# Attention by pairs of heads: half-row score products, values as the stationary operand, and an output that is transposed as it is made

### What does this kernel compute?

```python
def _attn_latent(h, w_qkv, sink, w_out, ck, cv, row, col):
    ...
    s_loc = jnp.where(valid, jnp.einsum('bkgnqd,bknjd->bkgnqj', qb, kw), -jnp.inf)
    s_ctx = jnp.einsum('bkgnqd,bkcd->bkgnqc', qb, ckf)
    ...
    p = jax.nn.softmax(jnp.concatenate([s_ctx, s_loc, s_sink], axis=-1), axis=-1)
    o = (jnp.einsum('bkgnqc,bkcd->bkgnqd', p[..., :lc], cvf)
         + jnp.einsum('bkgnqj,bknjd->bkgnqd', p[..., lc:lc + 3 * QBLOCK], vw))
    o = o.reshape(b, HC, n, HD)
    return _merge(o).astype(h.dtype) @ w_out
```

### What was edited?

The loop goes by pairs of heads, one with queries in rows 0 to 63 and one in rows 64 to 127. The two heads' score products each use only their half of the rows, and are issued in turn. In the product with the values, the 64 columns of values are stationary and the transposed weights (128 columns) move; the two heads of a pair write PSUM partitions 0 to 63 and 64 to 127 and are issued in turn, so the output comes out transposed. The 40 transposes at the end, and ScalarE's copies of them, are gone. The reciprocals of the sums are now needed along the columns: for each group of 8 heads, 8 small products (reciprocals broadcast as stationary operand, times the identity) spread them, VectorE copies them out of PSUM and multiplies. Score and exponential buffers are four instead of three, the PSUM banks for transposes are two instead of three. The order of heads in the output changes, so the rows of the output weights are loaded in that order, in four DMAs instead of one. The waits on keys and queries share one semaphore.

```diff
-    u += [("yT", 1, k, part) for k in range(KT) for part in range(2)]
...
-        PB = HTF[:, 0:1536].rearrange("p (b c) -> p b c", b=3)
-        PTB = HTF[:, 1536:3072].rearrange("p (b c) -> p b c", b=3)
+        PB = HTF[:, 0:2048].rearrange("p (b c) -> p b c", b=4)
+        PTB = HTF[:, 2048:4096].rearrange("p (b c) -> p b c", b=4)
         STEPS = TILES * HC
-        NM = HTF[:, 3072:3072 + STEPS]
-        RS = HTF[:, 3200:3200 + STEPS]
-        ES = HTF[:, 3328:3328 + STEPS]
-
-
-        MASKS = HTF[:, 3456:3456 + 8 * P // 2].bitcast(mybir.dt.bfloat16)
+        NM = HTF[:, 4096:4096 + STEPS]
+        RS = HTF[:, 4192:4192 + STEPS]
+        ES = HTF[:, 4288:4288 + STEPS]
+
+
+        MASKS = HTF[:, 4384:4384 + 8 * P // 2].bitcast(mybir.dt.bfloat16)
 
         BEFORE, AFTER, LAST = P, 3 * P, 5 * P
+
+        def head_of(n):
+
+            p, side = divmod(n % HC, 2)
+            a, i = divmod(p, 4)
+            return 8 * a + 4 + (i ^ 1) if side else 8 * a + i
 
...
         def dmas_of(item):
-            return {"mod": 2, "moe": 3}.get(item[0], 1) if item != ("in", "gates") else 2
+            if item == ("in", "gates") or item[0:2] == ("wout", 1):
+                return 2 if item[0] == "in" else 4
+            return {"mod": 2, "moe": 3}.get(item[0], 1)
 
...
+                elif kind == "wout" and item[1] == 0:
+                    _, l, c = item
+                    w = ins["w_out_even"][0].rearrange("(k p) n -> p k n", p=P)
+                    sp.dma_start(slot_cols(n, KT, 512), w[:, :, c * 512:(c + 1) * 512]).then_inc(a, 16)
                 elif kind == "wout":
                     _, l, c = item
-                    w = (ins["w_out_even"], ins["w_out_odd"])[l][0].rearrange("(k p) n -> p k n", p=P)
-                    sp.dma_start(slot_cols(n, KT, 512), w[:, :, c * 512:(c + 1) * 512]).then_inc(a, 16)
+                    w = ins["w_out_odd"][0].rearrange("(b s i d) n -> s d b i n", b=2, s=2, i=4)
+                    for side in range(2):
+                        for b in range(2):
+                            sp.dma_start(slot_cols(n, KT, 512)[HD * side:HD * side + HD, 4 * b:4 * b + 4],
+                                         w[side, :, b, :, c * 512:(c + 1) * 512]).then_inc(a, 16)
 
...
             def exponentials(n):
 
                 w = P * len(key_tiles(n // HC)[1])
+                m = HC * (n // HC) + head_of(n)
                 act.wait_ge(max_ready, n + 1)
-                if n >= 3:
-                    act.wait_ge(pt_done, n - 2)
-                act.activation(PB[:, n % 3, 0:w], PS[:, n % 3, 0:w], ACT.Exp, bias=NM[:, n:n + 1],
-                               accum_out=RS[:, n:n + 1]).then_inc(p_ready, 1)
+                if n >= 4:
+                    act.wait_ge(pt_done, n - 3)
+                act.activation(PB[:, n % 4, 0:w], PS[:, n % 4, 0:w], ACT.Exp, bias=NM[:, m:m + 1],
+                               accum_out=RS[:, m:m + 1]).then_inc(p_ready, 1)
 
             def take_transposed(n):
                 w = P * len(key_tiles(n // HC)[1])
                 act.wait_ge(pt_done, n + 1)
-                if n >= 3:
-                    act.wait_ge(pv_done, n - 2)
-                act.activation(PTB[:, n % 3, 0:w], PS[:, 3 + n % 3, 0:w], ACT.Copy).then_inc(pt_out, 1)
-
-            for n in range(STEPS + 2):
-                if n < STEPS:
-                    exponentials(n)
-                if n >= 2:
-                    take_transposed(n - 2)
-                if n % 8 == 1 and n > 8:
-                    g = (n - 8) // 8
-                    act.wait_ge(sink_arg, g + 1)
-                    act.activation(ES[:, 8 * g:8 * g + 8], ES[:, 8 * g:8 * g + 8], ACT.Exp).then_inc(sink_exp, 1)
-            for k in range(KT):
-                for part, (a, e) in enumerate(((0, 512), (512, T))):
-                    b = take(("yT", 1, k, part))
-                    act.activation(HT[:, k, a:e], b[:, 0:e - a], ACT.Copy).then_inc(unit_out, 1)
+                if n >= 4:
+                    act.wait_ge(pv_done, n - 3)
+                act.activation(PTB[:, n % 4, 0:w], PS[:, 4 + n % 2, 0:w], ACT.Copy).then_inc(pt_out, 1)
+
+            for p in range(STEPS // 2 + 1):
+                if p < STEPS // 2:
+                    exponentials(2 * p)
+                    exponentials(2 * p + 1)
+                    if p % 4 == 3:
+                        g = p // 4
+                        act.wait_ge(sink_arg, g + 1)
+                        act.activation(ES[:, 8 * g:8 * g + 8], ES[:, 8 * g:8 * g + 8], ACT.Exp).then_inc(sink_exp, 1)
+                if p >= 1:
+                    take_transposed(2 * p - 2)
+                    take_transposed(2 * p - 1)
             for t in range(TILES):
                 out_tile(1, t)
...
-            def normalise(g):
+            def shares(g):
 
                 c = slice(8 * g, 8 * g + 8)
                 dve.wait_ge(sink_exp, g + 1)
+                dve.wait_ge(p_ready, 8 * g + 8)
+                done(tt(ES[:, c], ES[:, c], RS[:, c], ALU.add))
+                done(dve.reciprocal(ES[:, c], ES[:, c]), shares_ready)
+
+            def heads_out(g):
+
+                t, b = divmod(g, 2)
+                o = QTT[:, 4 * b:4 * b + 4, t * P:(t + 1) * P]
+                dve.wait_ge(shares_spread, g + 1)
+                done(dve.tensor_copy(o, by_head(PS[:, 7 - g % 2, :])))
                 dve.wait_ge(pv_done, 8 * g + 8)
-                done(tt(ES[:, c], ES[:, c], RS[:, c], ALU.add))
-                done(dve.reciprocal(ES[:, c], ES[:, c]))
-                o = QR[:, g // 2, 512 * (g % 2):512 * (g % 2) + 512].rearrange("p (h i) -> p h i", h=8)
-                done(tt(o, PS[:, 6 + g % 2, :].rearrange("p (h i) -> p h i", h=8),
-                        ES[:, c].unsqueeze(2).to_broadcast([P, 8, HD]), ALU.mult), o_ready)
-
-            for n in range(STEPS):
-                h = n % HC
+                done(tt(o, by_head(PS[:, 6 + g % 2, :]), o, ALU.mult), o_ready)
+
+            def row_max(n):
+                h = head_of(n)
+                m = HC * (n // HC) + h
                 w = P * len(key_tiles(n // HC)[1])
                 dve.wait_ge(s_done, n + 1)
-                done(dve.tensor_reduce(NM[:, n:n + 1], PS[:, n % 3, 0:w], AX.X, ALU.max))
-                done(ts(NM[:, n:n + 1], NM[:, n:n + 1], SINK[:, h:h + 1], -1.0, ALU.max, ALU.mult), max_ready)
-                if n % 8 == 7:
-                    done(tt(ES[:, n - 7:n + 1], SINK[:, h - 7:h + 1], NM[:, n - 7:n + 1], ALU.add), sink_arg)
-                if n % 8 == 5 and n > 8:
-                    normalise((n - 8) // 8)
-            normalise(STEPS // 8 - 1)
+                done(dve.tensor_reduce(NM[:, m:m + 1], PS[:, n % 4, 0:w], AX.X, ALU.max))
+                done(ts(NM[:, m:m + 1], NM[:, m:m + 1], SINK[:, h:h + 1], -1.0, ALU.max, ALU.mult), max_ready)
+
+            for p in range(STEPS // 2 + 2):
+                if p < STEPS // 2:
+                    row_max(2 * p)
+                    row_max(2 * p + 1)
+                    if p % 4 == 3:
+                        g = p // 4
+                        c = slice(8 * g, 8 * g + 8)
+                        done(tt(ES[:, c], SINK[:, 8 * (g % 2):8 * (g % 2) + 8], NM[:, c], ALU.add), sink_arg)
+                if p >= 4 and p % 4 == 0:
+                    shares(p // 4 - 1)
+                if p >= 5 and p % 4 == 1:
+                    heads_out(p // 4 - 1)
...
-            def y_transposes(l, head):
-                for k in range(KT):
-                    for part, tiles in enumerate((range(4), range(4, 5))):
-                        b = begin(("yT", l, k, part))
-                        for j, t in enumerate(tiles):
-                            i = pe.transpose(b[:, j * P:(j + 1) * P], head(k, t), ident)
-                        i.then_inc(unit_done, 1)
-                out_of(("yT", l, KT - 1, 1))
-
             def out_tile(l, t):
                 for n in range(2):
                     w, _ = weights(("wout", l, n))
                     b = begin(("out", l, n, t))
                     for k in range(KT):
-                        i = pe.matmul(b, HT[:, k, t * P:(t + 1) * P], w[:, k, :], start=(k == 0), stop=(k == KT - 1))
+                        i = pe.matmul(b, (HT, QTT)[l][:, k, t * P:(t + 1) * P], w[:, k, :], start=(k == 0), stop=(k == KT - 1))
                     i.then_inc(unit_done, 1)
...
-            def scores(n):
-
-                t, h = n // HC, n % HC
+            def scores(p):
+
+                t = 2 * p // HC
                 local, cols = key_tiles(t)
-                b = PS[:, n % 3, :]
-                q = QTT[:, h // 2, t * P:(t + 1) * P]
-                kk = KTT[h % 2][:, h // 4, :]
-                if n >= 3:
-                    pe.wait_ge(p_ready, n - 2)
+                runs = [cols] if cols[-1] - cols[0] == len(cols) - 1 else [local, [TILES]]
+                if p >= 2:
+                    pe.wait_ge(p_ready, 2 * p - 2)
                 if t:
```

(91 more changed lines are left out.)

### What did one profiled run look like?

The page is one execution under the profiler, slowest core; times in us unless marked ns, Lnnn a source line. Parts: engine busy times, 40 slices in busy tenths (PEclk is TensorE's granted clock), DMA queues, the critical chain, the costliest instruction groups (busy, mean ns, idle before and its releaser), DMA issues. The chain is left out here.

```text
span 1898.5 us, 19923 instructions
## 1 busy us (share of the span) xinstructions
PE 1615.5 (85%) x7254; PEld 1009.3 (53%) x7263; DVE 652.7 (34%) x1298; ACT 468.3 (25%) x1033; POOL 249.1 (13%) x334
## 2 busy tenths in 40 slices
PE   2899999999899897994999927998999995999960
PEld 0565796566478785353444413336887463444430
DVE  0101256326434356536111123123444755111117
ACT  1311101123354451121111104115555110111111
POOL 2000110000045432003101031000000003111102
PEclk9899878999999998996999967997999986999995
DMA  9222400242110004437799857442001153899945
GB/s 297 92 89 95 183 1 1 89 136 75 59 46 23 1 1 164 147 114 276 275 319 331 323 128 223 156 148 74 1 1 73 61 188 100 284 336 330 340 170 144
DMA packets 127523, 279.72 MB, mean 147 GB/s; under 512 B 19328, under 2 KB 21588, under 8 KB 127308
## 3 DMA queue, kind: packets, MB, share of 16 engines
q1 hardware_dynamic: 111660, 222.16, 33.5%
q0 software_dynamic: 14528, 52.21, 8.7%
q10 hardware_dynamic: 1248, 4.19, 0.6%
HBM read 245.70 MB, written 32.84 MB: 147 GB/s over the span
## 5 line engine op out<-in xcount | busy, mean ns | idle before, releaser
L2547 PE MATMUL PS<-SLOTS,Z 128*128 128x512 f32 x576 | 264.0, 613 | 26.0 <-DMA SLOTS<-in_w_down 21.6
L2547 PEld LDWEIGHTS PS<-SLOTS,Z 128*128 128x128 f32 x576 | 110.0, 196 | 159.8 <-issue 158.2
L2137 PE MATMUL PS<-HT,SLOTS 128*128 128x320 f32 x640 | 174.7, 434 | 0.0
L2137 PEld LDWEIGHTS PS<-HT,SLOTS 128*128 128x128 f32 x640 | 120.9, 190 | 51.8 <-issue 2.6
L2478 PE MATMUL PS<-SLOTS,HT 128*128 128x512 f32 x320 | 141.4, 600 | 1.3 <-ACT HT L1461 1.3
L2566 PE MATMUL PS<-SLOTS,Z 128*128 128x512 f32 x288 | 130.1, 595 | 4.4 <-DVE Z L1943 4.4
L2147 PE MATMUL PS<-SLOTS,HT 128*128 128x512 f32 x240 | 108.7, 611 | 4.2 <-issue 4.2
L2621 PE MATMUL PS<-SLOTS,HT 128*128 128x512 f32 x240 | 109.1, 610 | 0.9 <-DMA SLOTS<-in_w_qkv_odd 0.9
L1939 DVE TENSOR_TENSOR Z<-Z,PS 128x256 f32<-128x256 f32 x36 | 15.2, 421 | 263.1 <-ACT Z L1344 263.1
L2478 PEld LDWEIGHTS PS<-SLOTS,HT 128*128 128x128 f32 x320 | 60.6, 192 | 74.8 <-issue 73.3
L2566 PEld LDWEIGHTS PS<-SLOTS,Z 128*128 128x128 f32 x288 | 52.2, 191 | 57.4 <-issue 54.1
(11 more groups left out here) (408 smaller groups left out, 2399.9 us busy)
## 6 DMA issues: line engine op xcount, KB each, us to landing
SLOTS<-in_w_mod SPq DMA_DIRECT2D x24, 2048.0 KB
SLOTS<-in_w_gate SPq DMA_DIRECT2D x36, 1024.0 KB
SLOTS<-in_w_up SPq DMA_DIRECT2D x36, 1024.0 KB
SLOTS<-in_w_down SPq DMA_DIRECT2D x36, 1024.0 KB
expert_rows<-Z SPq DMA_DIRECT2D x36, 512.0 KB, 12.5
SLOTS<-in_w_in_even SPq DMA_DIRECT2D x8, 2048.0 KB
SLOTS<-in_w_qkv_odd SPq DMA_DIRECT2D x3, 2048.0 KB
h_rows<-Z POOLq DMA_DIRECT2D x10, 512.0 KB, 11.3
```

What stands on the lines that cost most here:

```text
L2137: i = pe.matmul(b[:, 0:320], w[:, k, m * P:(m + 1) * P], HT[:, k, 320 * h:320 * h + 320], start=(k == 0), stop=(k == KT - 1))
L2547: x = pe.matmul(PS[:, 2 + u, :].rearrange("p (m c) -> p m c", m=2), XGT[:, u, k, :], w[:, :, k, :], start=(k == 0), stop=(k == KT - 1))
```

### How long did it take before?

| what | value |
|---|---|
| time, median of 3 runs | 1895.87 us (1895.73 to 1896.87) |
| the profiled execution | 1900.35 us, span 1898.5 us |
| TensorE busy over the span | 1615.5 us, 85% |
| attention steps, 1306 to 1462 us | TensorE busy 153.8 of 156 us, VectorE 73.1 us, ScalarE 83.6 us |
| granted TensorE clock, 1306 to 1326 us (tile 0) | 0.50 |
| granted TensorE clock, 1326 to 1350 us | 0.92 |
| granted TensorE clock, 1350 to 1462 us | 1.00 |
| ScalarE's exponential over 128x512, mean of one | 688 ns |
| VectorE's row maximum over 128x512, mean of one | 692 ns |
| VectorE's 128x512 product of output and reciprocals, mean of one | 691 ns |

### What was expected?

TensorE was taken to bound the attention, busy 153.8 of 156 us. Gain 44 us less cost 25 us, called about 20 us and a little more if switching is cheap, gave 1873 us, range 1848 to 1900.

### Faster or slower?

The kernel now needs 1.8% less time.

The kernel after the change takes 1864.17 us (median of 4, 1861.29 to 1866.09), the kernel before 1896.37 us (median of 4, 1895.73 to 1900.87). The ratio is 0.9823, 95% interval 0.9800 to 0.9846: 32 us faster. The forecast was 1873 us, 1848 to 1900.

The account below looks back on a forecast made before the run.

Parts of the forecast that it names:

- The overlap itself: Score and value products: two heads' half-array products run at once, taken as likely; a pair needs 3.0 us of TensorE, not 4.72.
- Changing between whole and half array: TensorE in the attention: switching between whole array, half rows and half columns adds an estimated 8 us.
- The chain through VectorE and ScalarE: Attention steps: two maxima, two exponentials and two copies of 588 ns, two transpose banks, give about 3.35 us a pair.
- The spreading: Per group of heads: 80 products add about 9 us, VectorE's extra 0.69 us copy holding up row maxima about 8.
- The dropped transposes: End of the attention: the 40 output transposes with their copies go, saving 7.3 us, all on the path.
- The way to be slower: Attention: half-array products run one after another, steps gain nothing, time about 1912 us; chance of slower 0.15.

### Why was the prediction right, and where its terms were off?

**The cause.** The kernel became faster because the products of two heads run at the same time, each in its half of TensorE's array. With both kinds of overlap taken away (scores over all rows again, the two heads' value products one head after the other in the same half) and all else of the change kept, the attention stage, from its first score product to the first product of the projection, took 168.6 us; with the change it takes 136.2 us, and before the change it took 168.0 us. So the overlap is worth 32.4 us, net of the gaps that the half-row products bring, and the rest of the change (no output transposes, spreading products, another pipeline) comes out at about nothing. Tile 0 ran at different clocks in the three; without it the overlap is worth 33.4 us and the rest of the change costs 4. The overlap of the scores alone is worth 8.0 us net of its own gaps (the kernel with scores over all rows had a stage of 144.2 us), or 9.7 without tile 0; the rest is that of the value products.

**The overlap itself** was assumed, since nothing in the old trace had it, and given the larger chance. That was right, and so was its size on the array: scores and values of a pair were to take 0.87 and 0.84 us for two heads, and less gaps of 0.20 and 0.19 us they do. In blocks of products by themselves 16 half-column products issued in turn took 1.89 us, 16 whole ones 3.77. The pair was to take 3.0 us of TensorE and takes 3.66, where two steps took 4.72.

**Changing between whole and half array** was put at 8 us for the whole attention, a figure that came from no row. It is 0.11 to 0.20 us at each of four places in a pair of heads, 0.66 us in all, some 10 us for the 16 pairs of tiles 2 and 3 alone. In blocks of products with no other engine at work each change cost 0.15 us (half columns) and 0.17 us (half rows). The Trainium skill, TensorEngine Tiling (Array Packing), section Tiling Modes, says that a change of tiling mode, and not of tile alone, drains the engine; it gives no price. The blocks agree: products in turn between two halves show no gap, those between whole and half do.

**The chain through VectorE and ScalarE** was to set the pace at 3.35 us a pair. It doesn't: in tiles 2 and 3 TensorE is busy 61.27 of 61.40 us and its transposes wait for no copy. Outside them transposes did wait for ScalarE's copies, the longest at the end of tile 0 (1.06 us) and at the end of the stage (1.28 us). With TensorE at 3.66 us a pair it couldn't have, so whether 3.35 us is the chain's length is not shown. This error and the one before it nearly cancel, by luck: 3.35 us and a fortieth of the 8 us for the changes make 3.55 us a pair, against 3.66 measured.

**The spreading** was charged twice, 9 us for its 80 products and 8 us for VectorE's extra copy holding up the row maxima. The kernel with both left out had a stage 8.3 us shorter. VectorE works 36.7 of 61.4 us in tiles 2 and 3, so 0.69 us every four pairs goes into its idle time. This term, 17 us forecast and 8 measured, is the step of the sum that failed most. The sum, 44 us gained less 25 added, makes 19 us; the forecast of 1873 us took off 23, and the stage gave 31.8. Some 9 of the 13 us between the sum and the stage are this term.

**The dropped transposes** were put at 7.3 us, all on the path. From the last mask product to the first product of the projection the old kernel took 14.4 us and the new one takes 8.6. That fits, though the two stretches don't hold quite the same work.

**Not in the forecast:** in the old kernel's three-key tiles (1 and 4) about every other step took 1.99 us instead of 1.76, since the values of a step waited 0.2 us for ScalarE's copy of its transposed weights. In the new order, by pairs, the values wait for no copy in these tiles. What that is worth by itself was not tried. The two rows are weight loads of value products from the timeline of the kernel before, in tile 4, where a step has six of them; the second waited:

```profile
1442.11 0.75 PEld L2690 LDWEIGHTS PS<-Z,HT 128*128 128x128 f32 x6
...
1444.10 0.74 PEld L2690 LDWEIGHTS PS<-Z,HT 128*128 128x128 f32 x6 [0.20 <-ACT HT L1447]
```

**The way to be slower** was the loss of the overlap, with 1912 us. The condition was the right one, the price too high by some 16 us: without overlap the stage is as long as before (168.6 against 168.0 us), not longer. The spreading, 8 us instead of 17, is some 9 of these 16 us; that the waits just named are most of the rest is argued, not shown.

**Open:** the slack of 4 us in the two profiled spans outside the stage, and just how much of tile 0's gain is its clock. Tile 0 took 19.5 us at a granted clock of 0.50 before, and 16.9 at 0.60 after; in the kernel without overlap it took 15.9 at 0.80. Tiles 1 to 4 with the end of the stage took 148.5 us before, 119.25 after and 152.7 without overlap: there the rest of the change costs 4 us, and tile 0 gives as much back. The clock isn't all of tile 0's gain: with the spreading left out it took 15.4 us at 0.50, the clock of before, and its group of spreading products took 1.76 us at that clock in the changed kernel. That makes an estimated 17.1 us at 0.50, 2.4 less than before.

### What carries over to other kernels?

Two products that use different halves of TensorE's rows or columns run at the same time if they are issued in turn, and cost together what one whole product does (1.89 and 1.98 us for 16 halves, 3.77 for 16 whole ones). With 64-wide heads that is a factor of up to two on both attention products; here, with the gaps, a pair's scores went from 1.72 to 1.07 us and its values from 1.90 to 1.03. Each change between whole and half array cost about 0.16 us, so longer runs of half-array work between changes should keep more of the factor; that was not tried here. Charge a side engine's extra work to the time only if that engine, or a chain through it, sets the pace in that stage; read its busy share in the very stretch.

### What did the runs show of the hardware that was not expected?

- Half-column products issued eight and eight instead of in turn take 3.26 us for 16, against 1.89 in turn: the order of issue alone decides. With four and four some overlap is left: the 16 records of a pair's values took 1.51 us so, 1.90 with both heads in one half, and 1.03 in turn. That it lies where one head's products end and the other's begin is argued, not shown.
- An f32 product has two records, and two such products in turn overlap record by record, even where each head has a single long product (tile 3 after the change; the starts are 0.01 us apart or less):

```profile
1378.50 0.69 PE L2691 MATMUL PS<-Z 64*128 64x512 f32 x1
...
1378.51 0.69 PE L2691 MATMUL PS<-SLOTS,Z 64*128 64x512 f32 x1
...
1379.04 0.59 PE L2691 MATMUL PS<-Z 64*128 64x512 f32 x1
1379.04 0.59 PE L2691 MATMUL PS<-SLOTS,Z 64*128 64x512 f32 x1
```

- A half-sized stationary operand gives little by itself: 0.20 us for a half-column product issued eight and eight against 0.24 us for a whole one.
